# A two-layer decoder trunk on eight cores: convolution phase in half blocks, and the last projection reading in token order

## The edit

It gives the convolution stage another order of steps: tiles "z" come two blocks behind their projection, one after each half of a block, and their sums "ls" one half block later; GpSimd's loads and diagonals are reordered to match. It lays hF out by time phase for this stage (ScalarE writes it so), so that the gating on VectorE is contiguous. "p2" reads zsN in token order, and its residual adds are contiguous. x is loaded into xr in four pieces instead of one, and modulation tiles move to the first attention units, four per unit, spread through the unit.

```diff
+    order, pending = [], []
+    lns = [("lst", 0)] + [("ln", 0, j) for j in range(16)]
+    for B in range(19):
         h, c = B // KC, B % KC
+        conv = [("z", 0, 2 * (B - 2)), ("z", 0, 2 * (B - 2) + 1)] if 2 <= B < 10 else [("z", 1, 2 * (B - 11)), ("z", 1, 2 * (B - 11) + 1)] if B >= 11 else []
...
+        for i in range(2):
+            if B < 16:
+                steps += [("p1", c, 2 * h + i)]
+            if B == 0 and i == 1:
+                steps = steps[:-1] + left + steps[-1:]
+            steps += [("ls",) + x for x in pending]
+            pending = [x[1:] for x in conv[i:i + 1]]
+            if B == 10:
+                steps += lns[:1 + 4] if i == 0 else lns[5:9]
+            elif B == 11:
+                steps += lns[9:13] if i == 0 else lns[13:17]
+            steps += conv[i:i + 1]
         if h == 0:
+            steps += [("p1T", c), ("sconv", c)]
+        order += spread(steps, extra)
+        if B == 9:
+            order += [("lsT",), ("lnT",)]
...
-    MOD_UNIT = {i: 1 + (i - 4) // 2 for i in range(4, 24)}
+    MOD_UNIT = {i: (i - 2) // 4 for i in range(4, 24)}
...
-        ORDER += steps_u[:8] + mods + steps_u[8:]
+        k = len(steps_u) // 5
+        for i in range(5):
+            ORDER += mods[i:i + 1] * (i < 4) + steps_u[i * k:(i + 1) * k if i < 4 else len(steps_u)]
...
# TensorE, pw2
-   ins = pe.matmul(ps[:], wp2[...], zsN[h][:, k, 2 * i:2 * i + 2, :], ...)
+   ins = pe.matmul(ps[:], wp2[...], zsN[h][:, k, :, 128 * i:128 * i + 128].rearrange("p s t -> p t s"), ...)
...
# ScalarE, affine_chunk
+                if s == "m1":
+                    out = hF[p // 2][:, c, 0:1024].rearrange("p (s t) -> p s t", s=4)[:, :, p % 2 * 128:p % 2 * 128 + 128]
+                    x = x.rearrange("p (t s) -> p s t", s=4)
...
# VectorE: attention_end no longer waits for xr; residual waits for its own piece
+                if key[0] == "wo" and f == 0:
+                    dve.wait_ge(*xr_ld[p].at(p))
...
# VectorE, glu
-                dve.scalar_tensor_tensor(u[:, :, 8 + i * 128:136 + i * 128], by_phase, ba, g_by_phase, ALU.add,
-                                         ALU.mult).then_inc(*mm.dve.tick(key))
+                dve.scalar_tensor_tensor(u[:, 2 * i:2 * i + 2, 8:264], a_part, ba, g_part, ALU.add, ALU.mult).then_inc(*mm.dve.tick(key))
...
# VectorE, pw2_residual
-                x = xr[:, f, h * 1024:(h + 1) * 1024].rearrange("p (t s) -> p s t", s=4)[:, 2 * i:2 * i + 2, :]
+                x = xr[:, f, p * 512:(p + 1) * 512]
...
# GpSimd, convolution stage
-            for B in range(15):
-                if B + 2 < 16:
-                    load_block(B + 2)
-                diagonals(2 * B + 2)
-                diagonals(2 * B + 3)
+            load_block(2)
+            load_block(3)
+            for B in range(2, 18):
+                if B == 10:
+                    load_block(12)
+                    continue
+                i = 2 * (B - 1) if B < 10 else 16 + 2 * (B - 10)
+                diagonals(i)
+                if B + 2 < 16:
+                    load_block(B + 2)
...
+                diagonals(i + 1)
...
# SyncE
-            sp.dma_start(out=xr[:, :, 0:2048], in_=xT[:, :, 2048:SEQ]).then_inc(*xr_ld.tick("x"))
+            sp.dma_start(out=xr[:, :, 0:512], in_=xT[:, :, 2048:2560]).then_inc(*xr_ld[0].tick(0))
...
+            for p in range(1, 4):
+                sp.wait_ge(*mm.full.at(("wo", p - 1, 0)) if p > 1 else nd.full.at((23, 4)))
+                sp.dma_start(out=xr[:, :, p * 512:(p + 1) * 512], in_=xT[:, :, 2048 + p * 512:2560 + p * 512]).then_inc(*xr_ld[p].tick(p))
```

More of the change, by code:

```diff
@@ L228, in conv_order @@
 def conv_order(left, side):
[L231 to L237, removed]
+    order, pending = [], []
     n_side = -(-len(side) // 6)
     bias = [("bias", p, f) for p in range(4) for f in range(KC)]
-    for B in range(16):
+    lns = [("lst", 0)] + [("ln", 0, j) for j in range(16)]
+    for B in range(19):
         h, c = B // KC, B % KC
[L242 to L256, removed]
+        conv = [("z", 0, 2 * (B - 2)), ("z", 0, 2 * (B - 2) + 1)] if 2 <= B < 10 else [("z", 1, 2 * (B - 11)), ("z", 1, 2 * (B - 11) + 1)] if B >= 11 else []
+        extra = side[B * n_side:(B + 1) * n_side] if B < 6 else []
+        if 2 <= B < 10:
+            extra = extra + bias[2 * B - 4:2 * B - 2]
+        elif 13 <= B < 17:
+            extra = extra + bias[16 + 4 * (B - 13):20 + 4 * (B - 13)]
+        steps = []
+        for i in range(2):
[10 more added lines that the diff above has]
+            steps += conv[i:i + 1]
@@ L265, in conv_order @@
         if h == 0:
-            order += steps[:1] + [("ls", 1, 15), ("lst", 1)] + spread(steps[1:], [("ln", 1, j) for j in range(16)])
+            order += steps[:1] + [("ls",) + x for x in pending] + [("lst", 1)] + spread(steps[1:], [("ln", 1, j) for j in range(16)])
             order += rest + [("rstd", "f1", 0), ("rstd", "f1", 1), ("p2T",)]
@@ L454, in emit @@
     rstdT = hi.alloc("rstdT", [128, TN], F32)
-    convst = hi.alloc("convst", [128, KC, CW - 1], F32)
+    convst = hi.alloc("convst", [128, KC, 32], F32)
     afin = pers.alloc("afin", [128, KC], F32)
@@ L600, in emit @@
         sb_ld, spb_done, smp_dve, smp_act = steps("sb_ld", 16), steps("spb_done"), steps("smp_dve"), steps("smp_act")
-        wo_ld, xr_ld = steps("wo_ld", 16), steps("xr_ld", 16)
+        wo_ld, xr_ld, xrT_ld = steps("wo_ld", 16), loads("xr_ld", 4), steps("xrT_ld", 16)
         t_full, t_act, t_dve = steps("t_full"), steps("t_act"), steps("t_dve")
@@ L946, in pw1 @@
                 if c == 0:
-                    pe.wait_ge(*chunk_aff.at(("m1", p, KC - 1)))
+                    pe.wait_ge(*chunk_aff.at(("m1", p // 2 * 2 + 1, KC - 1)))
                 for nm, wt in (("pa", wpa[B % 2]), ("pg", wpg[B % 2])):
@@ L1002, in pw2 @@
                         pe.wait_ge(*bwd[k // 2].at((h, k // 2)))
-                    ins = pe.matmul(ps[:], wp2[:, f // 2, k, f % 2 * 128:f % 2 * 128 + 128], zsN[h][:, k, 2 * i:2 * i + 2, :], start=(k == 0),
+                    ins = pe.matmul(ps[:], wp2[:, f // 2, k, f % 2 * 128:f % 2 * 128 + 128], zsN[h][:, k, :, 128 * i:128 * i + 128].rearrange("p s t -> p t s"), start=(k == 0),
                                     stop=(k == KC - 1))
@@ L1262, in affine_chunk @@
                 act.wait_ge(*chunk_mul.at((s, p, c)))
-                act.activation(hcols(hF, p)[:, c, :], tmp[MUL_I[(s, p, c)] % 2][:], AF.Identity, bias=modT[:, l, sh0 + c, 0:1],
+                out, x = hcols(hF, p)[:, c, :], tmp[MUL_I[(s, p, c)] % 2][:]
+                if s == "m1":
+                    out = hF[p // 2][:, c, 0:1024].rearrange("p (s t) -> p s t", s=4)[:, :, p % 2 * 128:p % 2 * 128 + 128]
+                    x = x.rearrange("p (t s) -> p s t", s=4)
+                act.activation(out, x, AF.Identity, bias=modT[:, l, sh0 + c, 0:1],
                                scale=Acol[:, idx, c:c + 1]).then_inc(*chunk_aff.tick((s, p, c)))
@@ L1539, in vector_program @@
                 dve.wait_ge(*w)
-            dve.wait_ge(*xr_ld.at("xs"))
             def own_terms():
@@ L1575, in residual_tail @@
                 dve.wait_ge(*t_full.at(key))
+                if key == "wo":
+                    dve.wait_ge(*xrT_ld.at("xs"))
                 if bias:
@@ L1628, in glu @@
                 ba, g = vec[:, V_BPW1 + c:V_BPW1 + c + 1], gsb[GATE_I[step] % 2]
-                by_phase, g_by_phase = mm.of(key)[:].rearrange("p (t s) -> p s t", s=4), g[:].rearrange("p (t s) -> p s t", s=4)
+                a_part, g_part = mm.of(key)[:].rearrange("p (s t) -> p s t", s=2), g[:].rearrange("p (s t) -> p s t", s=2)
                 dve.wait_ge(*mm.full.at(("pg", c, p)))
@@ L1633, in glu @@
                     dve.wait_ge(*fwd[B % 2].at(B - 2))
[L1634 to L1639, removed]
-                dve.scalar_tensor_tensor(u[:, :, 8 + i * 128:136 + i * 128], by_phase, ba, g_by_phase, ALU.add,
-                                         ALU.mult).then_inc(*mm.dve.tick(key))
+                if p < 2:
+                    dve.scalar_tensor_tensor(carry[:, c, 2 * i:2 * i + 2], a_part[:, :, 248:256], ba, g_part[:, :, 248:256], ALU.add, ALU.mult)
+                else:
+                    if p == 2:
+                        dve.tensor_copy(u[:, :, 0:8], carry[:, c])
+                    dve.scalar_tensor_tensor(convst[:, c].rearrange("p (t s) -> p s t", s=4)[:, 2 * i:2 * i + 2], a_part[:, :, 248:256], ba,
+                                             g_part[:, :, 248:256], ALU.add, ALU.mult)
+                dve.scalar_tensor_tensor(u[:, 2 * i:2 * i + 2, 8:264], a_part, ba, g_part, ALU.add, ALU.mult).then_inc(*mm.dve.tick(key))
             def glu_tail(step, c):
@@ L1708, in pw2_residual @@
                 key, h, i = ("p2", p, f), p // 2, p % 2
-                x = xr[:, f, h * 1024:(h + 1) * 1024].rearrange("p (t s) -> p s t", s=4)[:, 2 * i:2 * i + 2, :]
+                x = xr[:, f, p * 512:(p + 1) * 512]
                 dve.wait_ge(*mm.full.at(key))
```

(29 more changed lines are left out.)

## The program it belongs to

```python
def conformer_conv(h, w_pw1, b_pw1, w_dw, b_dw, ln_g, ln_b, w_pw2, b_pw2, buf):
    a, gate = jnp.split(h @ w_pw1 + b_pw1, 2, axis=-1)
    u = a * jax.nn.sigmoid(gate)
    ext = jnp.concatenate([prefix, u], axis=1)          # prefix: 30 rows
    z = depthwise_conv(ext, w_dw) + b_dw                # width 31, along time
    z = jax.nn.silu(layer_norm(z, ln_g, ln_b))          # over the 1024 channels
    return z @ w_pw2 + b_pw2, ext[:, -30:]

def trunk(...):
    for i in range(2):                                  # layer 0: attention, layer 1: convolution
        sh1, sc1, g1, sh2, sc2, g2 = split(silu(c) @ w_mod[i] + b_mod[i])
        h = rms_norm(x, g_mix[i]) * (1 + sc1) + sh1
        out = dilated_mixture(h, ...) if i == 0 else conformer_conv(h, ...)
        x = x + g1 * out
        h = rms_norm(x, g_ffn[i]) * (1 + sc2) + sh2
        x = x + g2 * swiglu(h, w_gate[i], w_up[i], w_down[i])
    return rms_norm(x, g_final)
```

## Where the time went without the edit

| what | value |
|---|---|
| median of 3 runs | 2725.06 us (2714.29, 2725.06, 2991.44) |
| profiled execution: its own time; span of the slowest core | 2708.04 us; 2706.5 us |
| busy, share of the span: PE, VectorE, ScalarE, GpSimd | 84%, 38%, 37%, 16% |
| 1736 to 1950 us (214 us), busy: PE, VectorE, GpSimd | 136.43, 117.47, 92.46 us; granted clock 0.82 |
| 1950 to 2070 us (120 us), busy: PE, VectorE, GpSimd | 62.19, 42.50, 48.13 us; granted clock 0.77 |
| 1085 to 1160 us (75 us), busy: PE; DMA share | 29.02 us; 0.76 |
| load of a modulation matrix piece (1024 KB written), issue to landing | 17.6 us median |
| load of x, 2048 KB, issue to landing | 11.0 us median |

### Profiler output for the unedited kernel

The page is one execution under the profiler, slowest core; times in us unless marked ns, Lnnn a source line. Parts: engine busy times, 40 slices in busy tenths (PEclk is TensorE's granted clock), DMA queues, the critical chain, the costliest instruction groups (busy, mean ns, idle before and its releaser), DMA issues.

```text
span 2706.5 us, 51971 instructions; the slowest of 8 cores (2688.0 to 2706.5 us)
## 1 busy us (share of the span) xinstructions
PE 2285.7 (84%) x19182; PEld 1350.1 (50%) x19394; DVE 1030.7 (38%) x1569; ACT 1007.0 (37%) x2074; POOL 432.3 (16%) x439
## 2 busy tenths in 40 slices
PE   1489998789999999388999999865645689999997
PEld 0157776577777777334444444433323334444443
DVE  1634353435454554344321221355441642212222
ACT  2654535254554545235321331232432543212211
POOL 0000011111111111122100110244334201001100
PEclk7689999999999999689999999977878899999998
DMA  8546576764453444844646454533242615454643
GB/s 172 155 91 99 104 127 94 114 106 81 81 93 58 93 82 72 190 63 52 84 69 96 60 67 70 74 64 58 35 63 28 92 21 75 73 88 71 101 87 102
DMA packets 295379, 230.46 MB, mean 85 GB/s; under 512 B 55776, under 2 KB 265312, under 8 KB 294112
## 3 DMA queue, kind: packets, MB, share of 16 engines
q0 software_dynamic: 215536, 151.39, 41.0%
q1 hardware_dynamic: 79600, 75.74, 9.3%
HBM read 336.88 MB, written 33.02 MB: 137 GB/s over the span
## 4 chain that ended last, share of the span: by engine, by line
PE 70%; DMA 10%; DVE 6%; issue 6%; ACT 4%; SPq 3%; POOL 2%; DVEq 0%; ACTq 0%; POOLq 0%
PE ps_b L904 21%; PE ps_b L927 11%; PE ps_b L719 10%; PE ps_b L693 7%; PE ps_b L679 5%; DMA Kx<-ck 5%; PE ps_b L951 4%; SPq L1998 2%; PE ps_b L765 1%; PE ps_b L741 1%; PE ps_b L769 1%; SPq L1990 1%; DVE prodb L1658 1%; POOL dg L1881 1%; PE ps_b L662 1%
## 5 line engine op out<-in xcount | busy, mean ns | idle before, releaser
L904 PE MATMUL ps_b<-hF,wg 128*128 128x512 bf16 x1371 | 330.0, 380 | 7.4 <-DMA wu<-w_up 3.2
L904 PE MATMUL ps_b<-hF,wu 128*128 128x512 bf16 x1372 | 329.4, 379 | 1.8
L719 PE MATMUL ps_b<-wq,hT 128*128 128x128 bf16 x4736 | 307.3, 224 | 0.0
L927 PE MATMUL ps_b<-aT,wd 128*128 128x512 bf16 x1378 | 304.7, 379 | 1.8
L1615 DVE TENSOR_TENSOR aT<-gsb,ps_b 128x512 bf16<-128x512 f32 x176 | 121.0, 688 | 459.0 <-PE ps_b L904 403.4
L719 PEld LDWEIGHTS ps_b<-wq,hT 128*128 128x128 bf16 x4736 | 294.0, 126 | 0.6
L693 PE MATMUL ps_b<-hT,wq 128*128 128x512 bf16 (+1 forms) x1180 | 277.4, 377 | 2.7 <-ACT QT L1113 0.8
L1461 DVE TENSOR_TENSOR Pb<-Pf,Eb 128x512 bf16<-128x512 f32 x192 | 132.8, 692 | 275.7 <-ACT Pf L1149 269.5
L1277 ACT ACTIVATE gsb<-ps_b 128x512 f32<-128x512 f32 x176 | 105.1, 597 | 351.6 <-PE ps_b L904 351.4
L904 PEld LDWEIGHTS ps_b<-hF,wu 128*128 128x128 bf16 x1408 | 137.9, 98 | 166.4 <-issue 0.5
L927 PEld LDWEIGHTS ps_b<-aT,wd 128*128 128x128 bf16 x1408 | 136.4, 98 | 162.2
(11 more groups left out here) (200 smaller groups left out, 3002.1 us busy)
## 6 DMA issues: line engine op xcount, KB each, us to landing
wst<-w_mod POOLq DMA_DIRECT2D x24, 1024.0 KB, 17.6
wg<-w_gate POOLq DMA_DIRECT2D x44, 512.0 KB, 5.8
wu<-w_up POOLq DMA_DIRECT2D x44, 512.0 KB, 8.0
wd<-w_down POOLq DMA_DIRECT2D x32, 704.0 KB, 7.0
wq<-wqkv POOLq DMA_DIRECT2D x24, 768.0 KB, 8.4
xstage<-xT SPq DMA_DIRECT2D x8, 2048.0 KB, 11.0
Kx<-ck POOLq DMA_DIRECT2D x96, 128.0 KB, 4.3
Vx<-ck POOLq DMA_DIRECT2D x96, 128.0 KB, 3.8
```

The lines of the kernel that those rows point to most:

```text
L719: ins = pe.matmul(ps[:, qi * 128:(qi + 1) * 128], hT[:, k, tlo:tlo + 127 * r + 1:r], wq[b][:, k, 256:384], start=(k == 0), stop=(k == KC - 1))
L904: ins = pe.matmul(ps[:], wt[:, k, j % 2 * 128:j % 2 * 128 + 128], hcols(hF, p)[:, k, :], start=(k == 0), stop=(k == KC - 1))
L927: ins = pe.matmul(ps[:], wd[q % 2][:, j, :], aT[:, j, p % 2 * 512:p % 2 * 512 + 512], start=(j == 0), stop=(j == NJ - 1))
```

## Expected

In the convolution stage TensorE was taken not to bound but to idle for zb, weights and uP. Gains of 95 + 5 + 17 - 5 = 112 us from 2720 gave 2608 us, range 2565 to 2660.

## Measured

New time over old: 1.0295, so slower.

The changed kernel takes 2801.54 us (median of 4 runs, 2792.49 to 3095.27), beside 2719.68 us for the kernel before on the same chips: a ratio of 1.0295, 95% interval 1.0254 to 1.0336. It is 3% slower; 2608 us was forecast. The medians contain a few runs about 300 us longer, of both kernels; the ratio leaves them out.

A forecast was written before the change was run, and what follows sets the result against it.

The forecast's parts named there:

- 112 us of gains on balance: Whole kernel: 95 convolution stage + 5 residual adds + 17 end of attention - 5 modulation tiles, taken from 2720 us.
- the way to a slower kernel: Last projection: token-order zsN read at a quarter of the pace, 256 matmuls adding 166 us, 2774 us; slower given 0.02.
- Contiguous residual adds, 5 us: Convolution stage, VectorE: adds of 1.15 us against 0.75 when contiguous, mostly hidden, so 5 us gained.
- The convolution stage, 95 us expected: 1736 to about 2112 us: removing TensorE's waits frees at most 131.5 us, part returns, 95 us kept.
- The late weights: Convolution stage: 45.0 us waiting for first-projection weights, DMA issued behind GpSimd's diagonals; a second block of lead gives about 12 us.
- The wait for zb: Convolution stage: TensorE's 70.1 us wait for copy zb should nearly vanish, with a projection between each convolution tile and its sums.
- some sharing: First eight convolution blocks: VectorE, busy about 117 of 214 us, sometimes shares its time with GpSimd.
- the 17 that I summed: First eight convolution blocks: about 17 us a block expected, rather than TensorE's 12.
- The end of attention, 17 us expected: TensorE waits 32.3 us for one cache load while 8 MB of x arrive; 2 MB first gives 17 us back.
- The modulation tiles, a loss of 5 us expected: First attention units: four tiles per unit of some 37 us, loads landing in 17.6 us, about fit; 5 us subtracted.

## Looking back

### Why the forecast of 2608 us was wrong

**The step that failed: TensorE's pace in the token-order read was taken as unchanged.** The forecast summed 112 us of gains on balance and had no term for the last projection reading bf16 elements 512 bytes apart. This read was named only as the way to a slower kernel, at a quarter of the pace and 166 us, and slower was given 2%. It is the main cause of the outcome: with that read (and the residual adds that belong to it) put back alone the changed kernel took 2645.12 us instead of 2801.54 (ratio to the kernel before 0.9746 instead of 1.0295), and added alone to the kernel before it took 2857.62 us against 2713.7. Its 256 matmuls cost 226.5 us instead of 65.7, and from the first to the last of them it is 242.7 us instead of 93.8 in the kernel before. The supposed pace and the measured one agree closely (6.9 us for eight matmuls against 1.73); what was wrong was to leave it out of the sum and to give it 2%. Nothing in the trace before showed a 512-column moving operand read at a step. The strided operands that attention has are loaded as weights of 128 columns.

**What sets the slow pace: how many elements lie in 16 bytes.** With the same projection read at other steps (a step of 2 takes every second element), an element cost 0.42 ns contiguous, 0.44 at step 2, 0.88 at step 4, 1.76 at step 8 and 1.69 in the token order. At step 8 it cost the same 1.76 ns where the granted clock was 1.00 and where it was 0.50, so the half clock is no cause: it came 3 to 5 us after the slow reads began at three places of the traces, though TensorE counted as busy all that time. It taxes other work, though: the short column sums between the groups lasted 0.60 us instead of 0.38. The page SBUF — State Buffer of the Trainium skill (section Door 1: The DMA port swizzle) would have warned: it gives 16-byte lines and a penalty for each new one.

**Contiguous residual adds, 5 us: a gain in the wrong place.** They fell from 1145 to 751 ns, about 13 us in all, but on VectorE, which then waited 172.1 us for TensorE's last projection.

**The convolution stage, 95 us expected, 40 us measured** (375.6 to 335.5 us from its first projection to the first matmul of the last projection). The late weights were judged rightly: 45.0 us of waits went to none. The wait for zb, ScalarE's copy of a convolved tile, was expected nearly to vanish; it fell only from 70.1 to 51.4 us, and the waits for the gated values uT rose from 11.4 to 37.8 us. Two reasons are seen. First, VectorE stands while GpSimd builds the diagonal matrices: a small VectorE product of 32 columns took 8.0 us instead of 0.23 in most blocks. With the read put back and the building of the diagonals left out as well, the kernel took 2618.82 us, 26 us less. I had allowed for some sharing, and a block of the first half took 20.5 us instead of the 17 that I summed. Second, in the two blocks with the first half's layer norm TensorE waits 13.2, 12.1 and 7.1 us, and my sum priced these blocks like any other. The trace shows a way to the first of them: the sigmoid of the gate stands on ScalarE behind the silu of four tiles and two loads of function tables of 1.28 us. With the read put back, spreading the norm over four blocks instead of two made the kernel slower, 0.9804 of the time before instead of 0.9746: a bias add then waited 10.7 us for the move that empties a buffer on the same bytes. So the bunching itself is not shown to be the cause, and what these blocks would gain by another order stays open.

**The end of attention, 17 us expected, 6 us read from the traces.** With x loaded in pieces the output projection began 14 us earlier after the issue of its weights, which landed in 20.0 us instead of 37.7. During that projection, though, a cache load stopped TensorE for 12.6 us, where such waits were 4.9 us before, and 8 us were given back by the time the first feed-forward network began. This was not isolated in a run.

**The modulation tiles, a loss of 5 us expected, a gain of 24 us read from the traces.** Before, TensorE waited 32.5 us for cache loads between 300 and 620 us, where those shared the DMA queue with the modulation matrices. With these moved ahead of the caches' jobs the waits are gone, while the waits before 300 us grew by about 12 us. I had priced only the new place of the loads, not what they had been delaying in the old one. This was not isolated in a run.

**Without the slow read the forecast would have come out partly by luck.** 2645 us lies in the range of 2565 to 2660, but the parts do not bear out their terms: 40 us for 95, 6 for 17 and a gain of 24 for a loss of 5 add up to 70 us of the 112.

### What to carry to other kernels

A layout that makes VectorE's operands contiguous can hand the stride to TensorE, which in this kernel streams the same tokens again for each of eight groups of output channels: here 0.4 us less on each of 32 adds was bought with 0.63 us more on each of 256 matmuls. Count the elements that a moving operand takes from each 16 bytes: of bf16, four were nearly free at the full clock, two cost twice, one four times. Price a change with several parts one by one on the chip, since the part that was to be the small gain can turn 2645 us into 2802.

### What the runs showed of the hardware that was not expected

- A bf16 moving operand read at a step cost about 1.76 ns for each 16-byte line touched (steps 2, 4 and 8), and at step 8 the same at a granted clock of 1.00 and of 0.50, where a contiguous one went from 0.22 to 0.40 us a matmul; at step 16 1.79 ns and 512 bytes apart 1.69 ns an element.
- TensorE's granted clock can fall from 1.00 to 0.50 while the profile shows it 100% busy, with such reads at 0.9 us a matmul; at step 4, 0.45 us a matmul, it stayed at 1.00 from 2089.2 to 2092.0 us and beyond. The slices of the page show the fall, and busy time alone hides it.
- A VectorE product of 32 float32 columns, SBUF to SBUF, lasted up to 8.6 us beside two GpSimd products of 4.1 us, and 0.31 us on the mean with these left out. In the kernel before it was the sample product of 496 columns that was long, 3.4 us on the mean against 0.67; that GpSimd was the reason there too is not tested.
